# Norm weight folded into the router weights and the gather's copies, a shorter routing, and a first team that begins at half the gather

## The edit

The norm's weight `norm2_g` no longer scales `z`. It is multiplied into the router weights once, and into `h_e` when the gather's result is copied out of PSUM, which now takes four copies of 128 columns in place of one of 512. The transposes for the logits read `xs` directly, in steps of four elements; `z` is now `xs` times the token's inverse root, made by ScalarE in eight pieces after the last block, and `pick_p` needs no second product. The experts' top 2 is taken over all 32 logits, with those of the other groups pushed down by 1e30, and the gates are computed after the first gather's `pick_p`. The ranks take two matmuls, and two more for the totals come after them. ScalarE computes SiLU in one activation. The first team stands ahead of the loop: its `up` of the first quarter comes after two quarters of the gather, and the other two quarters lie between quarters of `up`; it has no scatter of its own.

```diff
+            act.wait_ge(rstd_ready, 3)
+            for q in range(4):
+                for th in range(TH):
+                    cols = slice(q * NB, (q + 1) * NB)
+                    nc.scalar.activation(z[:, th, cols].rearrange("p (c q) -> p c q", c=4),
+                                         xs[:, th, cols].rearrange("p (q c) -> p c q", c=4), ACT.Copy,
+                                         scale=st[:, RSTD2 + th:RSTD2 + th + 1]).then_inc(z_done, 1)
+
+            act.wait_ge(g_max, 1)
             for th in range(TH):
-                act.wait_ge(g_max, th + 1)
                 nc.scalar.activation(g_exp[:, th, :], logit[:, th, 0:GROUPS], ACT.Exp, bias=small[:, th, 0:1],
                                      accum_out=small[:, th, 1:2]).then_inc(g_expd, 1)
+            act.wait_ge(e_max, 1)
             for th in range(TH):
-                act.wait_ge(e_max, th + 1)
                 nc.scalar.activation(small[:, th, 3:4], top8[:, th, 1, 1:2], ACT.Exp,
                                      bias=small[:, th, 2:3]).then_inc(e_expd, 1)
...
                 for j in range(4):
                     act.wait_ge(gather_done, g * 4 + (j + 1))
-                    nc.scalar.copy(h_e[:, 4 * j:4 * j + 4, :].rearrange("p c s -> p (c s)"),
-                                   ps[:, 2 + j % 2, :]).then_inc(h_e_ready, 1)
-
+                    for cc in range(4):
+                        c = 4 * j + cc
+                        last = nc.scalar.activation(h_e[:, c, :], ps[:, 2 + j % 2, cc * P:(cc + 1) * P], ACT.Copy,
+                                                    scale=g2_col[:, c:c + 1])
+                    last.then_inc(h_e_ready, 1)
+
+            act.wait_ge(g2_in, 16)
             gathered(0)
 
             def activate(it):
 
                 act.wait_ge(ring_used, it * TEAM_CHUNKS + UP_CHUNKS)
-                nc.scalar.activation(e_sb, ps[:, 0, :], ACT.Exp, scale=-1.0).then_inc(e_done, 1)
+                nc.scalar.activation(e_sb, ps[:, 0, :], ACT.Silu).then_inc(silu_done, 1)
...
-            def gain_x2(nb, th):
-                v.wait_ge(x2_done, 2 * nb + th + 1)
...
             def router_weights():
                 v.wait_ge(router_in, 80)
-                V.tensor_copy(gates_w[:, :, 0:GROUPS], stage_g.rearrange("p (c n) -> p c n", c=C))
+                v.wait_ge(g2_in, 16)
+                g2 = g2_col[:, :].unsqueeze(2)
+                V.tensor_tensor(gates_w[:, :, 0:GROUPS], stage_g.rearrange("p (c n) -> p c n", c=C),
+                                g2.broadcast_to([P, C, GROUPS]), ALU.mult)
+                V.memset(g_pad[:], OFF)
                 for g in range(GROUPS):
-                    last = V.tensor_copy(gates_w[:, :, GROUPS + g * 8:GROUPS + g * 8 + 8],
-                                         stage_r[:, g].rearrange("p (c n) -> p c n", c=C))
+                    last = V.tensor_tensor(gates_w[:, :, GROUPS + g * 8:GROUPS + g * 8 + 8],
+                                           stage_r[:, g].rearrange("p (c n) -> p c n", c=C),
+                                           g2.broadcast_to([P, C, PER_GROUP]), ALU.mult)
                 last.then_inc(router_laid, 1)
...
-            for th in range(TH):
-                gain_x2(OUT_BLOCKS - 1, th)
-            ordered(V.memset(g_pad[:], OFF))
             v.wait_ge(ssq_done, TH + 2 * OUT_BLOCKS)
             V.tensor_reduce(st[:, RSTD2:RSTD2 + TH], st[:, SSQ2:SSQ2 + 2 * OUT_BLOCKS].rearrange("p (b t) -> p t b", t=TH), AX,
                             ALU.add).then_inc(rstd_ready, 1)
             v.wait_ge(root_done, 2)
-            ordered(V.reciprocal(st[:, RSTD2:RSTD2 + TH], st[:, RSTD2:RSTD2 + TH]))
+            V.reciprocal(st[:, RSTD2:RSTD2 + TH], st[:, RSTD2:RSTD2 + TH]).then_inc(rstd_ready, 1)
+            v.wait_ge(rstd_ready, 3)
+
+            def mark(ins):
+                order[0] += 1
+                ins.then_inc(dve_order, 1)
+                return order[0]
 
             v.wait_ge(logits_done, 1)
+            r2 = [st[:, RSTD2 + th:RSTD2 + th + 1] for th in range(TH)]
             for th in range(TH):
-                last = V.tensor_scalar(logit[:, th, :], ps[:, 4 + th, 0:36], st[:, RSTD2 + th:RSTD2 + th + 1],
-                                       None, ALU.mult)
-            ordered(last)
-            ordered(V.tensor_copy(g_pad[:, :, 0:GROUPS], logit[:, :, 0:GROUPS]))
+                n = mark(V.tensor_scalar(g_pad[:, th, 0:GROUPS], ps[:, 4 + th, 0:GROUPS], r2[th], None, ALU.mult))
             for th in range(TH):
-                ordered(V.max(top8[:, th, 0, :], g_pad[:, th, :]))
-                V.tensor_scalar(small[:, th, 0:1], top8[:, th, 0, 0:1], -1.0, None, ALU.mult).then_inc(g_max, 1)
-                ordered(V.max_index(idx8[:, th, 0, :], top8[:, th, 0, :], g_pad[:, th, :]))
-            ordered(V.tensor_copy(idxf[:, :, 0, :], idx8[:, :, 0, :]))
+                mark(V.tensor_scalar(logit[:, th, :], ps[:, 4 + th, 0:36], r2[th], None, ALU.mult))
+            v.wait_ge(dve_order, n)
+
+            def top(a, src):
+                n = [mark(V.max(top8[:, th, a, :], src[:, th, :])) for th in range(TH)]
+                for th in range(TH):
+                    v.wait_ge(dve_order, n[th])
+                    last = mark(V.max_index(idx8[:, th, a, :], top8[:, th, a, :], src[:, th, :]))
+                V.tensor_scalar(small[:, :, 2 * a:2 * a + 1], top8[:, :, a, 0:1], -1.0, None,
+                                ALU.mult).then_inc((g_max, e_max)[a], 1)
+                v.wait_ge(dve_order, last)
+                ordered(V.tensor_copy(idxf[:, :, a, :], idx8[:, :, a, :]))
+
+            top(0, g_pad)
             for th in range(TH):
-                ordered(V.tensor_scalar(oh[:, th, 0, :], iota[:, 0:8], idxf[:, th, 0, 0:1], None, ALU.is_equal))
-            for th in range(TH):
...
+                n = mark(V.tensor_scalar(em[:, th, :], gid, idxf[:, th, 0, 0:1], OFF, ALU.not_equal, ALU.mult))
+            v.wait_ge(dve_order, n)
+            ordered(V.tensor_tensor(em, em, logit[:, :, GROUPS:36], ALU.add))
+            top(1, em)
+            ordered(V.tensor_tensor(oh, iota32.unsqueeze(1).unsqueeze(1).broadcast_to([P, TH, 2, EXPERTS]),
+                                    idxf[:, :, 1, 0:2].unsqueeze(3).broadcast_to([P, TH, 2, EXPERTS]), ALU.is_equal))
+            V.tensor_tensor(sel, oh[:, :, 0, :], oh[:, :, 1, :], ALU.add).then_inc(sel_ready, 1)
+            v.wait_ge(sel_ready, 1)
+            v.wait_ge(ranks_done, 1)
+            ordered(V.scalar_tensor_tensor(posm, ps[:, 1, 0:2 * EXPERTS].rearrange("p (t e) -> p t e", t=TH), 1.0, sel,
+                                           ALU.add, ALU.mult))
+
...
+            def pick_tokens(g):
+
+                it, col = slots(posm, g)
+                V.tensor_tensor(pick_p, col, it, ALU.is_equal).then_inc(pick_ready, 1)
+
+            pick_tokens(0)
+            v.wait_ge(totals_done, 1)
+            ordered(V.tensor_reduce(small[:, 0, 7:8], ps[:, 4, 64:96], AX, ALU.max))
+            V.tensor_scalar(flag[:, :], small[:, 0, 7:8], float(SLOTS), None, ALU.is_gt).then_inc(flag_ready, 1)
...
                 v.wait_ge(gather_done, it * 4 + 4)
                 if more:
                     pick_tokens(it + 1)
-                add_scattered(it)
-
...
+                if scattering:
+                    add_scattered(it)
+
+                v.wait_ge(silu_done, it + 1)
                 V.tensor_tensor(hm.rearrange("p (j q) -> p j q", j=J), e_sb.rearrange("p (q j) -> p j q", j=J),
                                 ps[:, 1, :].rearrange("p (q j) -> p j q", j=J), ALU.mult).then_inc(hm_ready, 1)
...
-            with v.Fori(0, TEAMS - 1) as it:
+            team(0, scattering=False)
+            with v.Fori(1, TEAMS - 1) as it:
                 team(it)
...
                 for th in range(TH):
-                    pe.wait_ge(z_done, 2 * nb + th + 1)
+                    pe.wait_ge(x2_done, 2 * nb + th + 1)
                     if nb:
                         pe.wait_ge(zT_copied, 2 * nb - 1 + th)
                     for cc in range(4):
-                        c = 4 * nb + cc
-                        last = nc.tensor.transpose(ps[:, 6 + th, cc * P:(cc + 1) * P], z[:, th, c * P:(c + 1) * P], ident)
+                        rows = xs[:, th, nb * NB:(nb + 1) * NB].rearrange("p (q c) -> p c q", c=4)[:, cc, :]
+                        last = nc.tensor.transpose(ps[:, 6 + th, cc * P:(cc + 1) * P], rows, ident)
                     last.then_inc(z_turned, 1)
...
-            mm(ps[:, 1, 0:32], before, sel[:, 0, :], start=True, stop=True)
-            mm(ps[:, 1, 32:64], ones, sel[:, 0, :], start=True, stop=False)
...
+            mm(ps[:, 1, 0:2 * EXPERTS], before, sel.rearrange("p t e -> p (t e)"), start=True, stop=False)
+            mm(ps[:, 1, EXPERTS:2 * EXPERTS], ones, sel[:, 0, :], start=False, stop=True).then_inc(ranks_done, 1)
+            mm(ps[:, 4, 64:96], ones, sel[:, 0, :], start=True, stop=False)
```

(199 more changed lines are left out.)

12 lines of the change are left out of this document (removed).

## What the kernel has to compute

```python
x = x + mixed
x = x + hier_moe(rms_norm(x, norm2_g[l]), w_group[l], w_router[l], w1[l], w3[l], w2[l])

def rms_norm(x, g):
    return x * rsqrt(mean(x * x, axis=-1) + EPS) * g

def hier_moe(h, w_group, w_router, w1, w3, w2):
    g_logits = h @ w_group                      # 4 groups
    g_sel = argmax(g_logits); g_gate = softmax(g_logits)[g_sel]
    e_logits = einsum('nd,gde->nge', h, w_router)[g_sel]   # 8 experts of that group
    top_v, top_i = lax.top_k(e_logits, 2)
    top_w = softmax(top_v) * g_gate
    comb = sum(one_hot(g_sel * 8 + top_i, 32) * top_w)
    a = einsum('nd,edf->nef', h, w1)            # 32 x 2048 x 512
    b = einsum('nd,edf->nef', h, w3)
    return einsum('nef,efd->nd', silu(a) * b * comb, w2)
```

## Where the time went without the edit

| | before |
|---|---|
| median of 3 runs | 1419.45 us (1419.27 to 1419.57) |
| profiled execution, its own time | 1419.5 us |
| its span in the profile | 1417.3 us |
| TensorE busy | 1058.2 us (75%) |
| VectorE busy | 385.4 us (27%) |
| ScalarE busy | 277.7 us (20%) |
| read from HBM | 478.85 MB |
| chain that ended last: DMA `ring<-w_dram` | 47% |
| chain that ended last: TensorE | 44% |
| matmuls of `up` (line 1412), 128x512 | 2048 of 802 ns, idle before them 229.9 us, 228.9 of it for the DMA |
| DMA in the page's 40 slices | 268 and 266 GB/s in the 13th and 14th, 421 to 423 from the 15th to the 39th |

### Profiler output for the unedited kernel

One profiled execution on the slowest core, in us unless ns is written; L12 is line 12 of the kernel. 1 busy time (PEld: TensorE's weight loads), 2 busy tenths in 40 slices (PEclk: granted clock), 3 DMA queues, 4 the chain that ended last, 5 costly groups with the idle time before them and its releaser, 6 DMA issues.

```text
span 1417.3 us, 15181 instructions
## 1 busy us (share of the span) xinstructions
PE 1058.2 (75%) x5978; PEld 587.0 (41%) x5978; DVE 385.4 (27%) x549; ACT 277.7 (20%) x433; POOL 62.4 (4%) x46
## 2 busy tenths in 40 slices
PE   7999999999996766667576556757756664765656
PEld 6988878888885413113113111312312221231211
DVE  4448976555654012012011001201201010110111
ACT  5445455446442001001000000100100000010000
POOL 1000251400100000000000000000000000000000
PEclk9999999999998888798688888878888788887868
DMA  8744644545656699999999999999999999999997
GB/s 271 237 144 163 207 141 158 178 150 175 217 178 268 266 421 422 422 422 421 421 422 422 422 422 422 422 422 422 422 422 423 422 422 422 422 421 421 421 422 295
DMA packets 97193, 481.54 MB, mean 340 GB/s; under 512 B 7768, under 2 KB 12016, under 8 KB 48384
## 3 DMA queue, kind: packets, MB, share of 16 engines
q1 hardware_dynamic: 96544, 478.91, 84.6%
q0 software_dynamic: 608, 2.07, 0.5%
HBM read 478.85 MB, written 2.10 MB: 339 GB/s over the span
## 4 chain that ended last, share of the span: by engine, by line
DMA 48%; PE 44%; SPq 3%; DVE 2%; issue 2%; ACT 1%; DVEq 0%; ACTq 0%
DMA ring<-w_dram 47%; PE ps L1412 10%; PE ps L1173 8%; PE ps L1175 8%; PE ps L1174 8%; SPq L330 3%; PE ps L1437 2%; PE ps L1374 1%; PE ps L1394 1%; DVE w_lo L734 1%; PE ps L1189 1%; DMA xs<-x_dram 1%; PE ps L1479 1%; PE ps L1205 0%; PE ps L1133 0%
## 5 line engine op out<-in xcount | busy, mean ns | idle before, releaser
L1412 PE MATMUL ps<-ring,flat 128*32 128x512 f32 x2048 | 329.5, 802 | 229.9 <-DMA ring<-w_dram 228.9
L1412 PEld LDWEIGHTS ps<-ring,flat 128*32 128x32 f32 x2048 | 88.9, 141 | 469.6 <-issue 469.6
L1173 PE MATMUL ps<-w_hi,zT_hi 128*128 128x512 f32 (+2 forms) x576 | 221.8, 385 | 1.7 <-DVE w_lo L734 1.7
L1437 PE MATMUL ps<-ring,flat 128*32 128x512 f32 x992 | 150.7, 762 | 92.7 <-DMA ring<-w_dram 92.1
L1174 PE MATMUL ps<-w_lo,zT_hi 128*128 128x512 f32 (+2 forms) x576 | 218.6, 380 | 0.0
L1175 PE MATMUL ps<-w_hi,zT_lo 128*128 128x512 f32 (+2 forms) x576 | 218.6, 379 | 0.0
L734 DVE TENSOR_TENSOR w_lo<-ring,w_hi 128x1024 fp32r<-128x1024 f32 (+2 forms) x144 | 180.8, 1275 | 137.5 <-ACT w_hi L463 136.8
L1099 DVE TENSOR_TENSOR xs<-xs,ps 128x512 f32<-128x512 f32 x64 | 44.0, 687 | 523.5 <-PE ps L1394 523.4
L463 ACT CAST w_hi<-ring 128x1024 fp32r<-128x1024 f32 (+2 forms) x144 | 143.2, 1015 | 104.7 <-PE ps L1175 98.3
L668 ACT ACTIVATE flat<-ps 128x512 f32<-128x512 f32 x8 | 4.8, 597 | 605.0 <-PE ps L1412 605.0
L1437 PEld LDWEIGHTS ps<-ring,flat 128*32 128x32 f32 x992 | 39.5, 135 | 197.4 <-issue 194.8
(11 more groups left out here) (187 smaller groups left out, 476.5 us busy)
## 6 DMA issues: line engine op xcount, KB each, us to landing
ring<-w_dram SPq DMA_DIRECT2D x380, 1024.0 KB, 19.0
ring<-w_in_dram SPq DMA_DIRECT2D x48, 1024.0 KB, 5.0
ring<-w_out_dram SPq DMA_DIRECT2D x16, 1024.0 KB, 5.1
ring<-w_in_dram SPq DMA_DIRECT2D x4, 608.0 KB, 8.3
ring<-w_in_dram SPq DMA_DIRECT2D x4, 576.0 KB, 3.8
xs<-x_dram SPq DMA_DIRECT2D x4, 512.0 KB, 9.1
ring<-w_dram SPq DMA_DIRECT2D x4, 512.0 KB, 11.6
ring<-w_dram SPq DMA_DIRECT2D x8, 256.0 KB, 12.0
```

The lines of the kernel that those rows point to most:

```text
L1173: mm(b, zh[:, c, t], wh, start=(c == 0), stop=False)
L1412: last = mm(ps[part, up, :], h_e[:, c, part], w[m][:, cc * NB:(cc + 1) * NB], start=(c == 0), stop=(c == C - 1))
L1437: last = mm(ps[part, 4 + n, :], hm_T[:, j, part], w[m][:, n * NB:(n + 1) * NB], start=(j == 0), stop=(j == J - 1))
```

## Timing with the edit

The kernel now needs 0.8% less time.

The median is 1407.82 us (1407.28 to 1409.29, 4 runs) beside 1419.43 us for the kernel before; the ratio is 0.992, with a 95% interval from 0.9903 to 0.9937. That is 11.6 us less. The profiled execution took 1407.93 us with a span of 1406.2 us, against 1417.3 us before.

A forecast was written before the change was run, and what follows sets the result against it. DMA paces the kernel at 421 to 423 GB/s from the fifteenth slice, with one 12.4 us hole. Savings of 1, 3.5 and 2 to 2.5 us plus up at half the gather take 11 us off: 1408.5 us, 8 in 10 within 1406.3 to 1412.5.

The forecast's parts named there:

- the hole in the weight stream: Weight DMA, full ring at about 463.1 us to first slot release near 475.5: 12.4 us standstill, 11 us of it won.
- The start of the gather: First team's gather, after the routing: starts near 454 us in place of 461.04.
- The term of the routing: Routing ahead of 456.46, TensorE idle 8.93 us: about a third of the small VectorE operations go, 3.5 us less.
- The start of the ranks to the start of the gather: 456.46 to 461.04: two rank matmuls for five, two VectorE operations for six, 2 to 2.5 us off 4.6.
- VectorE started on the logits: Ahead of the routing: the gain product before the last transposes goes, about 1 us sooner.
- the end of half the gather: First team: half the gather takes about 5.5 of 8.91 us, then the first up quarter frees slots at 463.
- a thing that can eat into the gain: ScalarE makes z, exponentials and four short copies a quarter, which may reduce the gain; no size given.
- SiLU behind the DMA: In the teams: one-step SiLU lies behind the DMA and brings nothing.
- The missing scatter of the first team: First team: dropping its scatter lies behind the DMA and brings nothing.
- Strided transposes: Projection units, bounded by TensorE: strided transposes may cost TensorE a little; no size given.
- The strongest way to slower: Each short copy costs like the long one: gathers grow some 7 us, stalls in seven teams, about 1457 us; slower 0.03.

The follow-up runs named there:

- a second set: The kernel after and the kernel with up at a quarter of the gather and later exponentials, timed again on one chip: 1408.23 and 1405.48 us.

## Looking back

### Why the prediction was right, and where it was not

**The main cause, the hole in the weight stream, was right.** The kernel became 11.6 us faster because the weight stream stood still for about 11.8 us less ahead of the first team; nothing else in the change moved the time by an amount that these runs show. The prediction said that the DMA paces the kernel from the fifteenth slice on, that it stands still once, from the filled ring at about 463.1 us to the first slots that up frees, and that the change shrinks this hole by about 11 us. The kernel went from 1419.43 to 1407.82 us, and the windows from 460 to 480 give the gain back in bytes: 13.1 us of the full rate of 422 GB/s were missing before, 1.35 after, 11.8 less against 11.6 measured. It is also causal: with only the first team's whole gather put back ahead of its up, up started 5.0 us later and the time rose by 4.5, to 1412.33 us; with only the half gather put into the kernel before, 3.4 us were gained.

**Its two parts.** The order of the first team, up begun at half the gather, is worth 3.4 us alone, and 4.3 to 4.5 us on top of the rest of the change; all the rest without it is worth 7.3 us (1419.61 to 1412.33), nearly two thirds. In that kernel the gather started 8.8 us sooner than before and up 6.9 us sooner (464.08 against 470.93), so the earlier gather fits the 7.3 us; no run takes the folded norm and the shorter routing apart. The change also reads 1.02 MB less from HBM, but all of it ahead of 440 us, where TensorE sets the pace: the last projection matmuls end at 441.63 before and 441.52 after.

**The start of the gather came sooner than predicted.** Near 454 was said, and 452.28 was measured, 8.8 us before the old 461.04. The term of the routing was mis-sized: a third of the VectorE operations, 3.5 us, was estimated, but from the first logits product to the ranks it fell from 8.3 us (448.12 to 456.46) to 3.6 (446.78 to 450.37), 4.75 us less. Some 0.7 us of this is a term that the prediction did not have. In the kernel before GpSimd clears two buffers for the first team's scatter just then, and a small copy on VectorE takes 0.91 us beside it, where others of its size take about 0.2:

```profile
447.66 1.80 POOL L432 MEMSET flat<- 128x2048 f32 x1 [86.96 <-PE ps L1279]
448.12 0.42 DVE L998 TENSOR_SCALAR flat<-ps,st 128x36 f32<-128x36 f32 x2
448.57 0.91 DVE L1001 COPY flat<-flat 128x8 f32<-128x8 f32 x1
```

The copy ends at 449.48, 0.02 us behind the first clearing, and in the two variants of the kernel before (SiLU alone, half the gather alone) it takes 1.39 and 1.38 us and ends 0.03 us behind it. The change drops both clearings along with the scatter. The rest of the shortening was not tried by itself; operations on the two token halves now overlap, which is argued from the code and the rows. The start of the ranks to the start of the gather fell from 4.58 to 1.91 us, 2.7 where 2 to 2.5 were said (seven VectorE operations became two; the prediction counted six); and VectorE started on the logits 1.3 us sooner, about 1 said.

**Up did not start with the end of half the gather.** This step failed, and hid the one before. The half gather took 5.62 us, where about 5.5 were forecast, and was over at 457.9, but up waited until 459.06 for ScalarE, which was named as a thing that can eat into the gain and left out of the sum. So the last 1.2 us of the gather's lead brought nothing. ScalarE's eight pieces of z took 8.86 us, and a table load of 1.28 us and the exponentials stood ahead of the copies. The two errors of over 1 us each cancelled, and up started half a us ahead of the forecast (454 and 5.5, so 459.5); that the time came out within 0.7 us of the 1408.5 said is in this part luck. With the exponentials behind the copies of the first two quarters and up begun at a quarter of the gather, up started at 456.75 and the kernel took 1405.31 us, 1405.48 in a second set; of this gain of 2.5 to 2.75 us on the kernel after 0.8 and 1.5 us are seen in the windows from 460 to 470; of the 3.8 us between the spans of the two later profiles 1.9 are in the stream from 440 to 490 and 0.8 in the last down matmuls, at a lower clock; the rest is not located.

**SiLU behind the DMA was right.** In the kernel before, one activation in place of ScalarE's exponential and VectorE's 4.5 us in each of eight teams gave 1419.57 us beside 1419.61. The missing scatter of the first team was not tried by itself. In the kernel before it lies between the first team's up matmuls, from 493.4 to 501.1 us, and the stream moved 421 to 423 GB/s from 490 to 505 with it, so it held up nothing there; from the first team's last up matmul to the output the profiles agree as well (873.5 us after, 872.9 before).

**Strided transposes cost next to nothing.** The prediction named a possible small cost on TensorE in the projections. A transpose of `xs` in steps of four elements takes 285 ns, one of the contiguous `z` took 276.

**The strongest way to slower did not happen.** It was that four short copies each cost what the long one did and the stream stalls in every team. Four copies of 128 columns take 1.14 us a quarter where one of 512 took 0.585, so a gather's copies grow by 2.2 us and not by 7, and the stream kept 422 GB/s from 490 to 1380 us as before.

### What to carry to other kernels

When a stream sets the time, look for the windows in which it stands still, and count bytes there: what a hole lacks in GB/s times its length, divided by the full rate, is about what can be won (here within some 1 us), and a saving elsewhere may bring nothing, as 4.5 us of VectorE in each of eight teams did here. The end of a hole hangs on one release; follow the chain back from it over all engines, since the engine that was idle before may hold it after the change. Work that only later steps need (gates, exponentials and their table load) belongs behind the work that frees the first buffers; here the kernel that did this, together with an earlier up, was the fastest.

### What the runs showed of the hardware

A step of four float32 elements costs the engines differently. On ScalarE a 128x512 activation that reads `xs` in such steps takes 1189 ns, one that reads it contiguously 631 (the squares of the same block); VectorE's product with both operands in such steps took 1086 ns and its contiguous addition, with one operand from PSUM, 682, so these two differ in more than the step; TensorE's transposes took 285 against 276. The Trainium skill ("SBUF — State Buffer", section "Specifications (TRN2)") states that lines are 16 bytes long and that each access that crosses to a new line pays a penalty; four float32 are such a line. The traces agree for ScalarE, and for VectorE as far as that pair shows it, and show almost none of it on TensorE.

TensorE's clock came back at different moments in one and the same work. Behind the routing the gather starts at the low level, 1.2 GHz, PEclk 0.50. With the same instructions up to there, the window from 460 to 465 shows 0.58 in the kernel before and 0.50 in the same kernel with half the gather alone, and the first 32 matmuls of the gather took 5.4 us in the first and 6.50 in the second; in the kernel after they took 5.62 us in one profile and 6.14 in another. In the kernel with half the gather alone up follows the gather at once, so about 1 us of this is on the release that ends the hole. In the kernel after it cost nothing: even the slower gather was over at 459.15, and the copies that up waits for at 459.77.

A copy on VectorE lasted as long as GpSimd's writing beside it. The small copy of the routing beside GpSimd's clearing of a 128x2048 buffer took 0.91, 1.38 and 1.39 us in three kernels and ended 0.02 to 0.03 us behind the clearing each time.

A core alone kept 420 to 423 GB/s in each slice of 35 us for some 880 us with transfers of 1 MB, whatever TensorE, VectorE and ScalarE did in them. The Trainium skill ("HBM Reference", section "Specifications (TRN2)") states about 425 GB/s for a core that streams alone, and these traces agree.
